# Second input projection of a two-block model: six pairs of weight columns by seven block products instead of plain products

## What was changed

Two of the seven rwkv blocks stay plain. The other five, and before them the first pair of gate tiles, are six pairs made by seven products each. For this:

- The sums of x that the seven products need are made once, beside the two plain blocks, as tiles of 128x2048 (4 depths by 512 tokens): three additions hi+lo by GpSimd, then three subtractions by DVE (`form` 4, 3 and 2), and the fourth sum by three more operations of GpSimd (`form` 5). ACT makes the high part of each (`form_hi`), DVE the rest (`form_lo`).
- Each pair: one DMA of 1 MB of weights, four sums, seven splits, three `kept` copies by ACT, four `z_sum` by DVE, three multiplications with `rs` by GpSimd (128x512), and for an rwkv pair the same token shift by DVE as before; for the gate pair ACT makes the sigmoid.
- The gates part has 14 tiles in place of 16, and the blend spreads them over the same wkv program.
- The norms of both latents' columns are taken within the first plain block; the loads of small weights for the wkv stage are spread over the last two pairs.

The diff, cut to its core:

```diff
                  (c0, cols3(w_in2, Z_KPE, QR)), (c0 + 32, cols3(w_in2, Z_KPE + 16, 16)),
                  (c0 + 48, cols3(w_in2, Z_KPE, 16)))])]
-    B_RWKV, rwkv_blocks = len(plan), (6, 2, 3, 0, 1, 4, 5)
-    plan += [wblock(w_in2, 0, KD, MLA_COLS + 256 * i, 256) for i in rwkv_blocks]
+    B_RWKV, rwkv_blocks, PLAIN_BLOCKS, GATE_PAIRS = len(plan), (6, 2, 3, 0, 1, 4, 5), 2, 1
+    plan += [wblock(w_in2, 0, KD, MLA_COLS + 256 * i, 256) for i in rwkv_blocks[:PLAIN_BLOCKS]]
     wt1 = Weights(nc, "w1", mem.w_run1, plan, turn=[i + (i >= B_LAT) for i in range(len(plan))])
-    before = [(wt1, i) for i in (len(plan) - 3, len(plan) - 3)]
+    before = [(wt1, len(plan) - 1)] * 2
     wt_g = Weights(nc, "w_gates", mem.w_gates,
-                   [wblock(w_in2, 0, KD, MLA_COLS + RWKV_COLS + P * i, P) for i in range(16)], before)
+                   [wblock(w_in2, 0, KD, MLA_COLS + RWKV_COLS + P * i, P) for i in range(2 * GATE_PAIRS, 16)], before)
...
+    z_pairs = [("gate", g) for g in range(GATE_PAIRS)] + [("rwkv", b) for b in rwkv_blocks[PLAIN_BLOCKS:]]
+    z_order, z_last = list(sevenfold(len(z_pairs))), len(z_pairs) - 1
+    wz = Sevens("w_z", False, mem.w_z, (4,) * len(z_pairs), d_seven[:2], Sz.V, Sz.A, Sz.V)
...
+    xz = Forms(*([op_block(part, 0, 0), op_block(part, 1, 0)] + [mem.x_z[n][1 + part][:] for n in (2, 3, 4, 5)] +
+                 [op_block(part, 1, 1)] for part in range(2)))
...
+        for m in range(len(row_blocks)):
...
+            if 0 <= pair < z_last - 1:
+                q.wait_ge(*Sz.T.of("zup", pair, 6))
+                wz.load(q, pair + 2, pair_source(pair + 2))
+            if pair == z_last - 1:
+                load_ranks(q)
+            if pair == z_last:
...
                 {4: lambda: spread_tensor(t, T, ncol[:, 1, :], "rs x", Sf.V.of("rs2_col"))})
 
         norm_q = {2: lambda: columns_tensor(t, T, nm_q, "cols q", Sz.G.of("latent_q", "sum", 2)),
+                  4: lambda: columns_tensor(t, T, nm_kv, "cols kv", Sz.G.of("latent_kv", "sum", 1)),
                   6: lambda: spread_tensor(t, T, ncol[:, 0, :], "rs q", Sz.V.of("col q"))}
-        norm_kv = {2: lambda: columns_tensor(t, T, nm_kv, "cols kv", Sz.G.of("latent_kv", "sum", 1)),
-                   6: lambda: spread_tensor(t, T, ncol[:, 0, :], "rs kv", Sz.V.of("col kv"))}
+        norm_kv = {3: lambda: spread_tensor(t, T, ncol[:, 1, :], "rs kv", Sz.V.of("col kv"))}
 
...
+            yield from block(B_RWKV + b, "rwkv", n, (norm_q, norm_kv)[b])
+        A, V = Sz.A, Sz.V
+        for q, n in z_order:
+            if n == 2:
...
+                t.wait_ge(*V.of("form lo", n))
+            seven_products(t, T, "zup", "zs", q, n, wz, xz, 0)
+            yield
 
...
-            if b:
-                wt1.hi_at(s, B_RWKV + b)
...
-            yield
...
+            wz.split_hi(s, 0, n)
+        s.wait_ge(*V.of("latent_q", 2))
+        spread_scalar(s, A, T, "rs kv", lat_rs)
+        form_hi(2)
+        landed(s, *d_lat)
+        form_hi(4)
+        s.wait_ge(*wt1.used(B_RWKV + 1))
+        form_hi(3)
...
+            i = 2 * b + c
+            row, t, mu = mem.z_row[c], mem.z_shift[c], vec["mu_rwkv_2"][:, i:i + 1]
+            if m < PLAIN_BLOCKS:
+                v.wait_ge(*V.of("rwkv", i, 1))
+            shift_free(v, m, c)
+            tt(v, t[:], row[:, 0:L], row[:, 1:L + 1], ALU.subtract).then_inc(*V.up())
+            v.wait_ge(*V.last())
+            stt(v, t[:], t[:], mu, row[:, 1:L + 1], ALU.mult, ALU.add).then_inc(*V.up("shift", *z_label(kind, b, c)))
...
+        def form_lo(n):
+            v.wait_ge(*A.of("form hi", n))
+            tt(v, xz.part(0, n), x_raw[n], xz.hi(0, n), ALU.subtract).then_inc(*V.up("form lo", n))
+
+        def z_sum(q, n):
+            v.wait_ge(*T.of("zup", q, 3 if n == 4 else n))
+            row_read(q + PLAIN_BLOCKS, Z_HALVES[n][0])
+            o, bank = z_part(q, n), ("zs", {1: "y", 4: "z", 5: "x", 6: "z"}[n], q)
+            if n == 5:
...
+                keep = {1: 0, 4: 4, 6: 2}[n]
+                v.wait_ge(*A.of("z kept", q, keep))
+                tt(v, o, psum.tile(*bank)[:], mem.kept_z[keep // 2][:], ALU.add).then_inc(*V.up("z sum", q, n))
...
+        def pair_shift(q):
+            if z_pairs[q][0] == "rwkv":
+                v.wait_ge(*Sz.G.of("z rs", q, 4))
+                v.wait_ge(*V.of("z sum", q, 5))
+                shift(q + PLAIN_BLOCKS, 1)
+                v.wait_ge(*Sz.G.of("z rs", q, 6))
+                shift(q + PLAIN_BLOCKS, 0)
...
+        wz.landed(v, 0)
+        wz.add_all(v, 0)
+        latent_column("q", 0)
+        latent_column("kv", 1)
         scale_latent("q", 0, 3, vec["g_q_a_2"])
...
+        rows_out(0)
...
+        shift(0, 0)
+        shift(0, 1)
+        scale_latent("kv", 3, 2, vec["g_kv_a_2"])
...
+        landed(v, *d_xk)
+        wz.landed(v, 1)
+        wz.add_all(v, 1)
+        for n in (0, 1):
+            wz.split_lo(v, 0, n)
+        landed(v, d_lat[1])
+        for n, x, y, row, col in ((4, x_raw[2], x_raw[3], 1, 1), (3, x_raw[3], mem.x_even[:], 0, 0), (2, x_raw[2], x_raw[3], 1, 1)):
+            v.wait_ge(*Sz.G.of("block", row, col))
+            if n == 4:
+                v.wait_ge(*Sz.G.of("block", 0, 1))
...
+            tt(v, x_raw[n], x, y, ALU.subtract).then_inc(*V.up("form", n))
+        form_lo(2)
+        for n in (2, 3, 4):
+            wz.split_lo(v, 0, n)
+        form_lo(4)
+        rows_out(1)
+        form_lo(3)
+        shift(1, 0)
+        shift(1, 1)
+        yield
+        for k, (q, n) in enumerate(z_order):
+            if n == 2 and 1 < q + 1 <= z_last:
+                wz.landed(v, q + 1)
+                wz.add_all(v, q + 1)
+            for q1, n1 in turned_over(k):
+                wz.split_lo(v, q1 + 1, n1)
+            if k and z_order[k - 1][1] == 6:
+                pair_shift(z_order[k - 1][0])
+            if n in Z_HALVES:
+                z_sum(q, n)
+            if k == 3:
+                form_lo(5)
+                for j in (5, 6):
+                    wz.split_lo(v, 0, j)
+            yield
+        pair_shift(z_last)
+        wt_g.split_lo(v, 0)
+        wt_g.split_lo(v, 1)
...
+        def block(o, row, col):
+            tt(g, o, op_block(0, row, col), op_block(1, row, col), ALU.add).then_inc(*G.up("block", row, col))
+
+        block(x_raw[2], 1, 1)
+        g.wait_ge(*Sz.V.of("x", KD - 1))
+        landed(g, d_lat[0])
+        block(x_raw[3], 0, 1)
+        g.wait_ge(*Sz.T.of("cols q"))
+        block(mem.x_even[:], 0, 0)
+        landed(g, *d_lat)
+        g.wait_ge(*Sz.A.of("form hi", 2))
+        tt(g, x_raw[5], op_block(0, 1, 0), xz.hi(0, 2), ALU.subtract).then_inc(*G.up())
+        g.wait_ge(*G.last())
+        tt(g, x_raw[5], x_raw[5], op_block(1, 1, 0), ALU.add).then_inc(*G.up())
+        g.wait_ge(*G.last())
+        g.wait_ge(*Sz.V.of("form lo", 2))
+        tt(g, x_raw[5], x_raw[5], xz.part(0, 2), ALU.subtract).then_inc(*G.up("form", 5))
+        yield
+        for q, n in z_order:
+            if n in (1, 4, 6):
+                g.wait_ge(*Sz.V.of("z sum", q, n))
+                tt(g, z_part(q, n), z_part(q, n), rs[:, hs(Z_HALVES[n][1])], ALU.mult).then_inc(*G.up("z rs", q, n))
...
+    GATES = 16 - 2 * GATE_PAIRS
+    gate_tiles = [(i, half) for i in range(GATES) for half in range(2)]```

Three places of the instruction order, as the program has them before and after.

On DVE, around the second plain block and the start of the seven products. Before, the end of the first two rwkv blocks (`w_lo` is the split of a later block's weights):

```order
L183 TENSOR_TENSOR w_lo_124<-w_raw_118,w_hi_121 128x2048 [waits w1_hi]
L183 TENSOR_TENSOR z_shift_227<-z_row_225 128x1024 [waits z_shift_out0,z_vector]
L193 SCALAR_TENSOR_TENSOR z_shift_227<-z_shift_227,vec_cols_57,z_row_225 128x1024 [waits z_vector]
L183 TENSOR_TENSOR z_shift_228<-z_row_226 128x1024 [waits z_shift_out1,z_vector]
L193 SCALAR_TENSOR_TENSOR z_shift_228<-z_shift_228,vec_cols_57,z_row_226 128x1024 [waits z_vector]
L183 TENSOR_TENSOR w_lo_122<-w_raw_116,w_hi_119 128x2048 [waits w1_hi]
```

219 lines of the change are left out of this document (151 added, 68 removed).

## What the kernel has to compute

```
x = first_block(...)                       # ends with rmsnorm(h, norm_final)
h = rmsnorm_2(x, g_mix)
z = h @ w_in                               # [1024, 1024] @ [1024, 672 + 1792 + 2048]
z_mla, z_rwkv, z_gate = split(z)           # 672, 1792 and 2048 columns
z_rwkv = z_rwkv + (previous token's z_rwkv - z_rwkv) * mu_rwkv      # token shift
... low-rank parts, decay, wkv7 scan and attention read z_rwkv and z_mla ...
gate = sigmoid(z_gate)
```

## Where the time went without the edit

| what | us |
|---|---|
| median of 3 runs | 2759.53 |
| lowest and highest of them | 2754.94, 2760.14 |
| the profiled execution | 2758.2 |
| span in its profile | 2756.4 |
| mean granted TensorE clock | 0.981 of full |
| busy: PE, DVE, ACT, POOL | 2645.3, 1792.2, 987.7, 400.3 |

### Its profile

How to read it: one execution, slowest core, us unless ns; L and a number is a source line. 1 busy time by engine, 2 the same in 40 slices (tenths; PEclk the granted TensorE clock), 3 DMA queues, 4 the chain that set the end, 5 groups by cost and what they waited for, 6 DMA issues and landing times.

```text
span 2756.4 us, 37636 instructions
## 1 busy us (share of the span) xinstructions
PE 2645.3 (96%) x15032; PEld 2140.6 (78%) x15032; DVE 1792.2 (65%) x2291; ACT 987.7 (36%) x1352; POOL 400.3 (15%) x345
## 2 busy tenths in 40 slices
PE   7989999999999999999999899889999999999998
PEld 6777888888787878877778577678888887888876
DVE  7795677777666565445553856645498886766554
ACT  5244443333333421024444543332343233433422
POOL 2001122222200000000002602303112221000211
PEclk9999999999999999999999999989999999999999
DMA  5332223233487513245557234243234447986411
GB/s 192 48 115 99 77 85 110 97 111 104 149 317 278 186 62 136 88 138 151 170 156 208 61 81 167 93 161 135 87 125 148 162 149 252 347 325 218 143 40 62
DMA packets 302445, 401.93 MB, mean 146 GB/s; under 512 B 66017, under 2 KB 180577, under 8 KB 299969
## 3 DMA queue, kind: packets, MB, share of 16 engines
q1 hardware_dynamic: 302272, 399.53, 42.8%
HBM read 278.51 MB, written 121.21 MB: 145 GB/s over the span
## 4 chain that ended last, share of the span: by engine, by line
PE 83%; DVE 9%; ACT 3%; issue 3%; DMA 1%; POOL 1%; SPq 0%; DVEq 0%; ACTq 0%; POOLq 0%
PE bank L915 8%; PE bank L918 8%; PE bank L916 8%; PE bank L1986 6%; PE bank L892 6%; PE bank L1987 6%; PE bank L1988 6%; PE bank L893 6%; PE bank L894 6%; PE bank L2591 2%; PE bank L3326 2%; PE bank L2592 2%; PE bank L2593 2%; PE bank L3356 1%; PE bank L4051 1%
## 5 line engine op out<-in xcount | busy, mean ns | idle before, releaser
L915 PE MATMUL bank<-hi,hi 128*128 128x512 f32 x1008 | 393.0, 390 | 2.7 <-ACT kept L2042 1.4
L183 DVE TENSOR_TENSOR w_lo<-w_raw,w_hi 128x2048 fp32r<-128x2048 f32 (+4 forms) x123 | 256.0, 2097 | 142.7 <-ACT w_hi L480 98.2
L1986 PE MATMUL bank<-w_hi,w_hi 128*128 128x512 f32 x756 | 296.3, 392 | 9.1 <-DVE w_lo L183 6.6
L1987 PE MATMUL bank<-w_lo,w_hi 128*128 128x512 f32 x756 | 295.7, 391 | 0.0
L1988 PE MATMUL bank<-w_hi,w_lo 128*128 128x512 f32 x756 | 295.6, 391 | 0.0
L892 PE MATMUL bank<-op_hi,w_hi 128*128 128x512 f32 x608 | 238.9, 393 | 2.4 <-DVE gates L950 1.5
L893 PE MATMUL bank<-op_lo,w_hi 128*128 128x512 f32 x608 | 237.4, 390 | 0.0
L894 PE MATMUL bank<-op_hi,w_lo 128*128 128x512 f32 x608 | 237.4, 390 | 0.0
L918 PE MATMUL bank<-hi,block_lo 128*128 128x512 f32 x576 | 224.1, 389 | 0.0
L916 PE MATMUL bank<-block_lo,hi 128*128 128x512 f32 x576 | 224.1, 389 | 0.0
L915 PEld LDWEIGHTS bank<-hi,hi 128*128 128x128 f32 x1008 | 189.4, 188 | 43.6 <-ACT kept L2042 2.2
(11 more groups left out here) (518 smaller groups left out, 5563.3 us busy)
## 6 DMA issues: line engine op xcount, KB each, us to landing
f_scratch<-f_out SPq DMA_DIRECT2D x189, 256.0 KB, 2.0
w_raw<-f_scratch SPq DMA_DIRECT2D x42, 1024.0 KB, 9.7
w_raw<-in_w_ffn_down SPq DMA_DIRECT2D x28, 1024.0 KB, 5.7
record<-record_scratch SPq DMA_DIRECT2D x16, 1024.0 KB, 5.4
block<-in_w_ffn_up SPq DMA_DIRECT2D x16, 1024.0 KB, 5.5
w_raw<-in_w_down SPq DMA_DIRECT2D x14, 1024.0 KB, 5.3
w_raw<-in_w_in SPq DMA_DIRECT2D x13, 1024.0 KB, 6.2
block<-in_w_gate SPq DMA_DIRECT2D x11, 1024.0 KB, 5.2
```

What stands on the lines that cost most here:

```text
L183: return e.tensor_tensor(out, x, y, op)
L915: t.matmul(ps[:], w.hi(q, n)[:, j, :], x.hi(i, n)[:, j, :], start=start, stop=False, skip_group_check=more)
L1986: t.matmul(ps[:], ws[0][:, j, wc], xs[0][:, j, :], start=start, stop=False, skip_group_check=more)
L1987: t.matmul(ps[:], ws[0][:, j, wc], xs[1][:, j, :], start=False, stop=False, skip_group_check=more)
```

## Expected

It took PE to bound the kernel, busy 96% of the span. Terms -16.4 + 21.7 + 7.5 + 8.0 + 4 + 5 = +29.8 on 2758.2 us gave 2788, or 2789 as median of runs; range 2757 to 2806.

## Timing with the edit

Run time went up by 1.0%.

The changed kernel takes **2786.37 us** (median of 4 runs, 2783.41 to 2788.64), the kernel before in the same comparison 2757.74 (2754.94 to 2760.14): the ratio is 1.0102, with a 95% interval of 1.0089 to 1.0114. It is 28.6 us slower. The forecast was 2789.0 with a range of 2757 to 2806.

The account below looks back on a forecast made before the run.

Parts of the forecast that it names:

- Products: In the six pairs, 72 matmuls fewer at 0.2275 us each, all on the path: -16.4 us.
- Entry: At the start of the pairs, DVE's queue and GpSimd's turns make product 5 of pair 0 start late: +21.7 us.
- both end at 1091.5, as before: At the entry, the two plain blocks, with the same norm work, would end at 1091.5, as in the kernel before.
- rival C: Worse than forecast: norm spread waits behind pair 0's sums, turns cost 5.3, wkv loses cover; +50 us, 2809, chance 0.15.
- an operation on a bank isn't held up: For DVE beside GpSimd: operations on a bank aren't delayed; two `z_row<-bank,rs` took 1.28 us.
- Pairs: Between pairs, DVE needs 13.4 us while PE has 10.9 us of products: 2.5 late three times, +7.5 us.
- Exit: Ahead of the gates, their weight split comes behind the last pair's sum, a turn and shifts: +8.0 us.
- Clock: After new PE gaps the clock halves, up to 1.7 us each; exit and half of three pairs counted: +4 us.
- Gates and wkv: In the wkv part, two gate tiles leave, but shorter gaps between gates uncover waits on DVE and ACT: +5 us.
- I take three quarters as kept: In the wkv part, three quarters of the 21.84 us of the two leaving gate tiles are saved.
- A: Rival: GpSimd's turns hardly cost DVE anything at the entry; +5 us, 2764, chance 0.17.
- B: Rival: PE stays the bound and the kernel is faster, waiting at the exit only; -10 us, 2749, chance 0.08.

Follow-up runs that it names:

- e5: The changed kernel with the diffs of e1, e2 and e4 together: 2738.90 us, ratio 0.9934 to the kernel before.
- e8: The kernel before with a lead of 8 gate steps in place of 4, all 16 gate tiles kept: 2747.79 us, ratio 0.9966 to the kernel before.
- e3: The changed kernel with GpSimd's last three 128x2048 operations done on 128 columns only, behind a memset: 2770.41 us, a single run.
- e4: The changed kernel with all sums of x on DVE, pair 1 loaded and summed earlier, and splits and a `z_sum` reordered at the entry: 2763.97 us.
- e2: The changed kernel with the next pair's sums and first split ahead of `z_sum` 1, and ACT's high parts made once weights land: 2773.67 us.
- e1: The changed kernel with the gates' first weight split moved ahead of the last pair's last sum and shifts: 2775.67 us.
- e6: The kernel before with 14 gate tiles in place of 16, the last two not computed: 2729.77 us, ratio 0.9888 to the kernel before.

## Looking back

### Why the prediction was right, and which of its steps were not

The sum was +29.8 us and the measurement +28.6. The mechanism came as forecast in stage z, but the terms were not all that good: the largest misses cancelled, and that the sum is this near is luck.

- **Products, -16.4.** 72 matmuls less in the trace, as said. e5 shows that they are worth having once nothing waits: against e8, which has 26 spread steps too, it is 8.9 us faster (2738.9 to 2747.8). PE still waits 3.6 us in its stage z.
- **Entry, forecast +21.7, measured 28.7.** Product 5 started at 1133.98; with no stall it would have been the forecast's 1107.9 less the 2.6 us by which this trace is ahead, 1105.3. The mechanism and its rows came as described (waits ended by `sum_lo` and `x_lo`, three splits of 5.0 beside three wide GpSimd operations), and e3 and e4 show it. What failed is the step "both end at 1091.5, as before". The norm columns waited 3.66 us behind DVE's last sum of pair 0 and its turn, and PE then ran at half clock from 1056.7 to 1063.5, which lost 3.4 more; so the latents' rows came later to DVE, which stood idle for PE at 1067.59 and 1082.12. Product 0 of pair 0 started at 1096.01, 7.1 us behind the 1088.9 that "as before" would be in this trace, and that is the whole miss of 7.0. The forecast had this wait only in rival C. The turns were 4.3 each in place of 3.8, another 1.5, and small terms behind them gave as much back. (Where the forecast says that a list without turns ends at 1116.5, taking its four turns, 3 x 3.8 and 1.1, out of 1129.6 gives 1117.1.) Its row for "an operation on a bank isn't held up" shows no such thing, since GpSimd did nothing beside it; the changed kernel does: `z_row<-bank,rs` took 0.69 us at 1137.02 while a GpSimd multiplication of 128x512 ran from 1135.72 to 1137.39.
- **Pairs, forecast 3 x 2.5, measured 3 x 2.77**, at q = 2, 3 and 4, in the order of work that the forecast lists. e2 removed them.
- **Exit, forecast +8.0, measured 8.11**; e1 removed it. One term of it was right by luck: ahead of the last shifts the forecast has a turn of GpSimd, 1.1 us, and in the trace DVE's idle 1.15 us there is put down to the store that frees the shift's tile (`z_scratch<-z_shift`), while GpSimd's scaling (1247.90, 1.26 us) runs beside no operation of DVE until 1248.97. And the split that was "ready 10 us ahead" before began 9.8 us ahead and ended 8.6 ahead (1190.88 + 1.23).
- **Clock, forecast +4, measured about 15 in all, some 6.5 outside the entry.** The 6.5 are what the forecast's term stood for: after every one of the three pair waits came 3.4 us at half clock, 1.7 lost each (half of them had been counted), and the exit lost 1.4. In the entry, where the forecast put the clock's cost at nothing because DVE is the later one there, the stretches that PE worked through lost 3.4, 2.6 and 2.9. The first was not hidden: it delayed what DVE needed, and is a part of the entry's 28.7.
- **Gates and wkv, forecast +5, measured -3.5** (25.3 us less where 21.84 of products left). The failing step is that "I take three quarters as kept" is the section's only term: it had forgotten what goes with the number of tiles, the spread of the steps. The change of the spread from 30 to 26 gave 9.3 us (291.7 to 282.4, before and e8) that the forecast put at nothing. The three quarters themselves fit: with the spread held at 26 steps, the wkv part is 282.4 us with 16 tiles (e8, 1197.97 to 1480.37) and 265.6 with 14 (e6), 16.8 us of 21.84 or 5.0 not kept. 5.0 - 9.3 = -4.3, near the -3.5. But these are single traces: the same 14 tiles and 26 spread steps took 261.8 us in e1 and 266.35 in the changed kernel, and by the medians of whole runs, each against the kernel before of its own comparison, e6 is 19.7 us shorter than e8. So 2 to 5 us were not kept, and it isn't shown more closely. The gain is an accident of the number of tiles, and the lead of e8 brings it to the kernel before too.
- **Rivals.** A (turns cost nothing, 2764) is refuted by e3. B (faster) did not come about, but e5 shows its condition to be within reach: with entry and pairs repaired the kernel is faster. Of C, the norm spread behind pair 0's sums was true; its cost in wkv was not.

Against the profiled execution the account is this. Stalls and clock of stage z: forecast 21.7 + 7.5 + 8.0 + 4 = 41.2, measured 51.7, 10.5 too low. Wkv part: 8.5 too high. And 5.3 us that the trace of after is shorter elsewhere, where the forecast has no term: 2.6 ahead of stage z, by the stretch at half clock that is missing there, and 2.7 behind the wkv part, of which the cause stays open (the stretches at half clock there are not fewer than before). 10.5 - 8.5 - 5.3 = -3.3 is the difference between +29.8 and the spans' 26.5. The number was nearer than its terms. (The entry's 28.7 contain some 9 us of lost clock, which are in the clock's 15 too and are counted once in the 51.7.)

What stays open: why 28 spread steps come with 21 us of waiting and 27 with 10. The runs show that the lead decides and that it does so by no simple order; that it works through the phase is argued, and there is no rule here to compute it by. Whether a lead other than 2, 3, 4, 6 is better still was not tried for e5, nor others than 4 and 8 for the kernel before.

### What to carry to other kernels

Work moved from VectorE to GpSimd is free only while VectorE's own operations with two SBUF inputs are not queued beside it: each such operation can stand still for one whole GpSimd operation, so wide GpSimd operations belong where VectorE is idle or has one of its inputs in PSUM (the row at 1137.02), or in narrow pieces, and a row of the trace with both engines back to back tells the price. On an engine that others wait for, put what the next consumer needs ahead of what nobody waits for; here that was worth 10.7 us for one line. And when an edit changes the number of steps that a fixed blend spreads over another stage, hold the blend constant in one run: here the change moved it from 30 to 26 steps unasked, worth 9.3 us, and other leads cost up to 20.

### What the runs showed of the hardware that was not expected

- A short wait of TensorE costs more than its length. Each of the three waits of 2.77 us was followed by 3.4 us at 1.2 GHz, 1.7 us lost, and when the waits went (e2) the stretches went too. But length alone does not decide it: the wait of 2.61 us in e4, which ended at 1129.05, has a granted clock of 1.00 in it and in the 20 us behind it. What does decide it no run here shows. Of the wait of 11.17 us (1111.5 to 1122.7) the last 8 lie in the stretch of 13.7 us at 0.50, and PE worked through the 5.7 that were left.
- A GpSimd memset of 128x2048 (1.83 us, e3) ran beside a DVE operation with two SBUF inputs (2.29 us, from 1097.38) and held it up by nothing: 2.29 is what the same operation takes at 1098.76 in the changed kernel. Nor did the memset wait: it began 0.11 us behind the DVE operation and was over at 1099.32, before it, where the GpSimd operation in the same place that reads SBUF took 2 us more than alone. The Trainium skill (SBUF — State Buffer, "Who interferes with whom") says that contention is with a GpSimd instruction that reads SBUF and not with one that only writes; this row agrees.
- GpSimd pays as well: 6.53 us in place of 4.56 for the operation that began 0.13 us behind DVE's 2.29.
